# Two decoder layers with product-key experts: one split instruction per expert unit instead of two halves

## The chip, the cores and the metric

The kernel runs on one core of a Trainium2 chip. The metric is the time of one execution on the device in microseconds (us); the median over the runs is given. One more execution is recorded by the hardware profiler; its span goes from the first to the last instruction.

## The reference

A decoder of two layers on 256 tokens of width 2048, all in float32. Layer 0 mixes tokens by stick-breaking attention (16 heads), layer 1 by latent attention on one shared compressed key/value. Behind each mixer stands a product-key expert layer, which is where most of the work lies. Cut to what matters (the norms ahead of each part and the residual adds are left out):

```
q   = h @ w_q                                   # 8 heads, 2 halves of 128
s1, s2 = q . keys_1, q . keys_2                 # 128 scores per half
v1, i1 = top_k(s1, 16); v2, i2 = top_k(s2, 16)
top_sc, pos = top_k(v1[:, None] + v2[None, :], 16)
ids = i1 * 128 + i2 at pos;  g = softmax(top_sc)
act = gelu(sum_d u[ids] * h)                    # 8 * 16 experts per token of 16384
out = sum_e (g * act)_e * v[ids]_e
```

The kernel does not gather the experts: it multiplies all tokens with all 16384 rows of u, scatters the gates into a table of zeros (16384 x 256), and multiplies gate times gelu with all rows of v.

## The kernel before, in words

All weights come as one stream of 647 units of 128 x 2048 float32 values (1 MB each), in the order of `PHASE_UNITS`. For each layer's experts there are 128 units of u (called U units here; one gives the activations of 128 experts for all tokens) and 128 units of v (V units; one adds 128 experts to the outputs). SyncE loads unit n into one of four slots of `raw` as soon as unit n - 4 has been split (line 434).

To keep float32 accuracy in TensorE's fast format every unit is split: `hi` is the value rounded to fp32r, made by ScalarE (line 546, in `split_hi`), and `lo` is the rest, raw - hi, made by VectorE (line 905, in `split_lo`) or by GpSimd (line 496, in its own `split_lo`). hi and lo have four slots of 1024 columns, `HALF_SLOTS`; unit n takes two of them, slots 0 and 1 if n is even, 2 and 3 if it is odd. So each unit is split in two halves. Each half has its own events: `hi_ready[s]`, `lo_ready[s]`, and `used[s]`, which TensorE raises when it has read the half. The hi of half s waits until the unit two before has been read from that slot.

`gpsimd_takes` says which halves' lo GpSimd makes. In the expert stages: the second half of each of the first 26 U units (of which the change leaves the first two as they are); none from unit 26 to 127, while GpSimd scatters gates; and in V units slot 3 alone, which is the second half of units with an odd number. The V units start at number 208 in layer 0 and 519 in layer 1.

Every engine runs its instructions in the order in which the program gives them. The order around the change:

- ScalarE, U unit j (`peer`): hi of unit j + 2 (`LEAD` is 2), sometimes a store of activations, then the gelu of tile j (line 671), which waits for VectorE's sum of that tile.
- VectorE, U unit j: lo of unit j + 2; then the sum of tile j: a reduction (line 922) and a scaling with the row of inverse norms (line 924) that raises `a_free`; then one step of the routing for j up to 23: steps of one half (a top 16 of the scores), steps of a pair (a top 16 of 256 sums), and from tile 10 on the decoding of positions (products at line 1133, wide reductions at line 1143).
- TensorE, U unit j: waits for `a_free` of tile j - 2, whose bank it takes, then 8 matmuls of hi and 8 of lo for the first half, and 8 of lo and 8 of hi for the second (lines 1503 and 1506). Some of the first tiles carry four small matmuls of the routing (line 1626).
- V units go in groups of four with one set of coefficients. TensorE does 24 matmuls per unit (lines 1704, 1706, 1708). VectorE, behind the lo of unit t + 2: `weigh` of the next group at the group's first unit (line 1189), `coefficients_lo` at its third (line 1193). ScalarE, at the second unit, ahead of the hi: `coefficients_hi` (line 677), which waits for `weigh`. TensorE waits for `coefficients_lo` ahead of each group.

Where a unit is split today:

```
for j, s, k in halves(n0):
    if k > 0:
        act.wait_ge(used[s], k)
    half = raw[:, slot, j * HALF:(j + 1) * HALF]
    ...
        act.activation(hi[:, s, :], half, ACT.Copy).then_inc(hi_ready[s], 1)
```

Of the kernel before, what the change touches and what calls it, by code (L numbers as in the profile page):

```python
# [29 lines left out]
F32 = mybir.dt.float32  # L30
# [5 lines left out]
ALU = mybir.AluOpType  # L36
ACT = mybir.ActivationFunctionType
# [18 lines left out]
RAW_SLOTS = 4  # L56
HALF_SLOTS = 4
LEAD = 2
TILES = NKEYS
# [147 lines left out]
def build_program(nc, x, x_t, positions, stream, keys, gains, final_g, inv_freq, out):  # L207
    with ExitStack() as ctx:
# [188 lines left out]
        def halves(n0):  # L397

            for j in range(2):
                h = 2 * n0 + j  # L400
                yield j, h % HALF_SLOTS, h // HALF_SLOTS

        def gpsimd_takes(n0, s):
# [8 lines left out]
            return s % 2 == 1 if busy else s == HALF_SLOTS - 1  # L412

        def unit_done(engine, n0):

            *_, (_, s, k) = halves(n0)
            engine.wait_ge(used[s], k + 1)
# [5 lines left out]
        def _(sp):  # L423
# [6 lines left out]
            def load(n0):  # L430
                if n0 >= RAW_SLOTS:

                    for j, s, k in halves(n0 - RAW_SLOTS):
                        sp.wait_ge(lo_ready[s], k + 1)
                slot = n0 % RAW_SLOTS
                sp.dma_start(raw[:, slot, :], stream[n0]).then_inc(raw_in[slot], 16)
# [32 lines left out]
        def _(pool):  # L469
# [21 lines left out]
            def split_lo(n0):  # L491

                for j, s, k in halves(n0):
                    if gpsimd_takes(n0, s) and n0 < N_UNITS:
                        pool.wait_ge(hi_ready[s], k + 1)
                        pool.tensor_tensor(lo[:, s, :], raw[:, n0 % RAW_SLOTS, j * HALF:(j + 1) * HALF],  # L496
                                           hi[:, s, :].bitcast(F32), ALU.subtract).then_inc(lo_ready[s], 1)
# [30 lines left out]
        def _(act):  # L528
            steps = Steps(act, act_step)

            def split_hi(n0, parts=(0, 1)):
# [4 lines left out]
                if n0 == U0["rope"]:  # L536
                    act.wait_ge(rope_scaled, 1)
                for j, s, k in halves(n0):
                    if j not in parts:
# [355 lines left out]
        def _(dve):  # L895
            steps = Steps(dve, dve_step)

            def split_lo(n0, parts=(0, 1)):
                for j, s, k in halves(n0):
                    if not gpsimd_takes(n0, s) and n0 < N_UNITS and j in parts:  # L900
                        dve.wait_ge(hi_ready[s], k + 1)
                        half = raw[:, n0 % RAW_SLOTS, j * HALF:(j + 1) * HALF]
# [586 lines left out]
        def _(pe):  # L1489
            mm = pe.matmul  # L1490

            def feature_half(n0, j, ps, high_first, rows=None):

                _, s, k = list(halves(n0))[j]
                for run, high in enumerate((high_first, not high_first)):
                    pe.wait_ge((hi_ready if high else lo_ready)[s], k + 1)
                    for q in range(KT // 2):
# [23 lines left out]
            def tokens_by_columns(n0, pair, act, kt0, kt_end, width=512, k_tiles=2, middle=None):  # L1521

                for j, s, k in halves(n0):
                    pe.wait_ge(lo_ready[s], k + 1)
                    if middle:
# [69 lines left out]
            def head_products(n0, a0, act, middle=lambda j: None):  # L1595

                for j, s, k in halves(n0):
                    pe.wait_ge(lo_ready[s], k + 1)
                    middle(j)
# [59 lines left out]
            def last_columns(out0):  # L1659

                tiles = (TILES - 2, TILES - 1)
                for q in range(QUARTERS):
                    j, at = q // 2, slice(512 * (q % 2), 512 * (q % 2 + 1))
                    for t in tiles:
                        g, i = divmod(t, GROUP)
                        _, s, k = list(halves(out0 + t))[j]
                        pe.wait_ge(lo_ready[s], k + 1)
                        for c in range(NC_TOK):
# [17 lines left out]
            def peer(layer):  # L1686
# [3 lines left out]
                def out_unit(t):  # L1690
# [5 lines left out]
                    for j, s, k in halves(out0 + t):  # L1696
                        pe.wait_ge(lo_ready[s], k + 1)
                        for c in range(NC_TOK):
# [18 lines left out]
                def last_unit():  # L1717
# [3 lines left out]
                    for j, s, k in halves(out0 + t):  # L1721
                        pe.wait_ge(lo_ready[s], k + 1)
                    for c in range(NC_TOK):
# [94 lines left out]
            pe.wait_ge(a_free, idx + 1)  # L1818
            pe.wait_ge(lo_ready[s0], k0 + 1)
            for kt in range(KT):  # L1820
# [6 lines left out]
            pe.wait_ge(used[s0], k0 + 1)  # L1827
            pe.wait_ge(lo_ready[s1], k1 + 1)
            pe.sem_inc(used[s1], 1)
# [187 lines left out]
```

## Time and profile before

| | |
|---|---|
| time, median of 3 runs | 3693.86 us (3693.47 to 3694.22) |
| span of the profiled execution | 3691.7 us; the median of the runs is 2.2 us longer |
| instructions | 47266 |
| TensorE matmul, busy | 3666.4 us |
| VectorE, busy | 2159.2 us |
| ScalarE, busy | 1673.3 us |
| GpSimd, busy | 1435.9 us |
| granted TensorE clock, mean | 0.999 of full speed |

Engines: PE is TensorE's matmul and PEld its weight load, DVE is VectorE, ACT ScalarE, POOL GpSimd, SP SyncE. Matmuls are pipelined, so one matmul's duration is longer than the step from one to the next, and a merged row of many matmuls begins with the first one's start. "Idle before" is the time in which the engine did nothing ahead of an instruction, with what ended it. Times in a timeline are us from the start of the span.

### The profile page before, as it was taken

Reading aid. Unit: us, or ns where it says so; the run is one execution under the profiler, and the core shown is the slowest. Engines: PE = TensorE matmul, PEld = TensorE weight load, DVE = VectorE, ACT = ScalarE, POOL = GpSimd, SP = SyncE. Lnnn points to the kernel's source line nnn. Section 1 sums busy time; section 2 is a strip of 40 time slices with the busy share of each in tenths; the row PEclk is TensorE's granted clock in tenths of the full one; section 3 lists DMA queues with packets and bytes.
Section 4 is the critical chain, followed back from the end, with each engine's and each line's share of the span. In section 5 each row is a group of like instructions: output and inputs, shape, how many; then the busy total and the mean of one; then the engine's idle time right before and its main releaser. Section 6 shows DMA issues by size and latency. Waiting matters only on the chain.

```text
span 3691.7 us, 47266 instructions
## 1 busy us (share of the span) xinstructions
PE 3666.4 (99%) x19072; PEld 3148.9 (85%) x19072; DVE 2159.2 (58%) x3076; ACT 1673.3 (45%) x2032; POOL 1435.9 (39%) x791
## 2 busy tenths in 40 slices
PE   8999999999999999999999999999999999999998
PEld 7888888888888888888889888888888888888887
DVE  5565799666666444444456558966666654444444
ACT  4365444444444444444455544444444444444444
POOL 2211344777882222222212124478788312222221
PEclk9999999999999999999999999999999999999999
DMA  9844568998777677767754355577777776666674
GB/s 350 277 160 164 190 203 267 261 259 233 216 211 240 245 242 244 243 236 243 245 188 160 121 189 187 210 214 216 209 214 213 216 262 233 247 241 244 233 250 169
DMA packets 255433, 825.51 MB, mean 224 GB/s; under 512 B 88816, under 2 KB 154352, under 8 KB 171760
## 3 DMA queue, kind: packets, MB, share of 16 engines
q1 hardware_dynamic: 128832, 718.38, 56.1%
q10 hardware_dynamic: 52656, 103.82, 7.9%
q0 software_dynamic: 73728, 0.29, 4.4%
q8 instruction: 151, 2.47, 0.3%
q14 instruction: 66, 0.54, 0.0%
HBM read 752.94 MB, written 69.47 MB: 223 GB/s over the span
## 4 chain that ended last, share of the span: by engine, by line
PE 99%; DVE 1%; DMA 0%; ACT 0%; issue 0%; DVEq 0%; SPq 0%; ACTq 0%
PE bank L1503 32%; PE bank L1506 17%; PE bank L1704 12%; PE bank L1708 12%; PE bank L1706 12%; PE bank L1533 3%; PE bank L1535 3%; PE bank L1534 3%; PE bank L1626 0%; PE bank L1607 0%; PE bank L1608 0%; PE bank L1609 0%; PE bank L1874 0%; DVE lo L905 0%; PE bank L1875 0%; PE bank L1567 0%
## 5 line engine op out<-in xcount | busy, mean ns | idle before, releaser
L905 DVE TENSOR_TENSOR lo<-raw,hi 128x1024 fp32r<-128x1024 f32 x1015 | 1253.8, 1236 | 1348.3 <-ACT hi L546 1345.7
L546 ACT ACTIVATE hi<-raw 128x1024 fp32r<-128x1024 f32 x1278 | 1349.8, 1058 | 1339.9 <-PE bank L1708 699.8
L496 POOL TENSOR_TENSOR lo<-raw,hi 128x1024 fp32r<-128x1024 f32 x263 | 634.3, 2412 | 2029.5 <-ACT hi L546 2029.5
L1503 PE MATMUL bank<-act_t,hi 128*128 128x512 f32 x5120 | 1224.4, 391 | 10.7 <-ACT hi L546 9.6
L1503 PEld LDWEIGHTS bank<-act_t,hi 128*128 128x128 f32 x5120 | 941.5, 188 | 193.5 <-issue 9.6
L513 POOL DMA_INDIRECT w_rows<-gate,place_u x512 | 797.3, 1557 | 201.9 <-issue 151.3
L1506 PEld LDWEIGHTS bank<-act_t,lo 128*128 128x128 f32 x5120 | 659.3, 191 | 26.4 <-issue 1.4
L1506 PE MATMUL bank<-act_t,lo 128*128 128x256 f32 x5120 | 673.2, 283 | 1.1 <-DVE lo L905 1.1
L1704 PE MATMUL bank<-hi,wa 128*128 128x512 f32 x2024 | 623.2, 389 | 0.9 <-DVE stage L924 0.9
L1706 PE MATMUL bank<-lo,wa 128*128 128x512 f32 x2024 | 623.1, 389 | 0.0
L1708 PE MATMUL bank<-hi,wa 128*128 128x512 f32 x2024 | 623.0, 389 | 0.0
L1704 PEld LDWEIGHTS bank<-hi,wa 128*128 128x128 f32 x2024 | 379.8, 188 | 80.1 <-issue 1.2
L1706 PEld LDWEIGHTS bank<-lo,wa 128*128 128x128 f32 x2024 | 379.9, 188 | 78.9
L1708 PEld LDWEIGHTS bank<-hi,wa 128*128 128x128 f32 x2024 | 379.9, 188 | 78.9
L671 ACT ACTIVATE stage<-stage 128x256 f32<-128x256 f32 x256 | 106.9, 418 | 512.8 <-DVE stage L924 377.2
L922 DVE TENSOR_REDUCE bank<-bank 128x256 f32<-128x512 f32 x282 | 195.5, 693 | 9.7 <-PE bank L1503 9.7
L924 DVE TENSOR_TENSOR stage<-bank,inv_row 128x256 f32<-128x256 f32 x256 | 108.6, 424 | 8.7
L1533 PE MATMUL bank<-hi,ot_t 128*128 128x512 f32 x256 | 101.2, 395 | 1.3 <-DVE mv_tok L1000 1.3
L677 ACT ACTIVATE wa<-acts 128x1024 fp32r<-128x1024 f32 x64 | 67.2, 1051 | 73.9 <-DVE acts L1189 73.9
L1535 PE MATMUL bank<-hi,ot_t 128*128 128x512 f32 x256 | 99.8, 390 | 0.0
L1534 PE MATMUL bank<-lo,ot_t 128*128 128x512 f32 x256 | 99.7, 389 | 0.0
L1193 DVE TENSOR_TENSOR wa<-acts,wa 128x1024 fp32r<-128x1024 f32 x64 | 79.9, 1249 | 0.0
(235 smaller groups left out, 1862.7 us busy)
## 6 DMA issues: line engine op xcount, KB each, us to landing
raw<-in_stream SPq DMA_DIRECT2D x647, 1024.0 KB
w_rows<-zeros SPq DMA_DIRECT2D x64, 512.0 KB, 8.7
act_rows<-stage ACTq DMA_DIRECT2D x64, 512.0 KB
acts<-act_rows ACTq DMA_DIRECT2D x64, 512.0 KB, 4.3
w_part<-w_rows ACTq DMA_DIRECT2D x64, 512.0 KB, 5.5
w_rows<-gate,place_u POOLq DMA_INDIRECT x512
xt_in<-in_x_t SPq DMA_DIRECT2D x4, 512.0 KB, 7.9
x_res<-in_x SPq DMA_DIRECT2D x2, 1024.0 KB, 14.4
```

Source lines behind the costliest of these rows:

```text
L496: pool.tensor_tensor(lo[:, s, :], raw[:, n0 % RAW_SLOTS, j * HALF:(j + 1) * HALF], hi[:, s, :].bitcast(F32), ALU.subtract).then_inc(lo_rea ...
L513: pool.indirect_dma_start(rows, bass.IndirectOffsetOnAxis(ap=place_u[:, c, k:k + 1], axis=0), gate[:, c, k:k + 1], None, compute_op=ALU.ad ...
L546: act.activation(hi[:, s, :], half, ACT.Copy).then_inc(hi_ready[s], 1)
L905: dve.tensor_tensor(lo[:, s, :], half, hi[:, s, :].bitcast(F32), ALU.subtract).then_inc(lo_ready[s], 1)
L1503: ins = mm(ps[:], hi[:, s, at], act_t[:, kt, :, :].rearrange("p w t -> p (w t)"), start=(kt == 0), stop=(kt == KT - 1), skip_group_check=True)
L1506: ins = mm(ps[:, 0:S], lo[:, s, at], act_t[:, kt, 0, :], start=False, stop=False, skip_group_check=True)
L1533: mm(o, a_hi, w_hi, start=(kt == 0), stop=False)
L1534: mm(o, a_hi, w_lo, start=False, stop=False)
L1535: ins = mm(o, a_lo, w_hi, start=False, stop=(kt == kt_end - 1))
L1704: mm(o[:], a_hi, hi[:, s, at], start=first, stop=False)
L1706: mm(o[:], a_hi, lo[:, s, at], start=False, stop=False)
L1708: ins = mm(o[:], a_lo, hi[:, s, at], start=False, stop=last)
```

## The change

In the units of the expert stages, from the third U unit of a layer to the third from last V unit (`expert_unit`), the hi is made by one ScalarE instruction of 2048 columns over both slots, which waits until both slots have been read and raises one event. Where GpSimd makes no part of the unit's lo (`whole_lo`), VectorE makes the lo by one instruction of 2048 columns, which waits for the one hi event and raises one lo event. In expert units of which GpSimd makes the second half, lo stays in two halves, VectorE's and GpSimd's, and both wait for the one event of the whole hi. As the events are no longer raised once per half, `tally` counts per slot how often each has been raised, and every wait on them takes its count from `hi_of` and `lo_of`; the eight other places change in this way alone and are left out below.

```diff
+        def expert_unit(n0):
+            return any(U0[f"peer{k}"] + LEAD <= n0 < U0[f"peer{k}"] + 2 * TILES - LEAD for k in range(2))
+        def whole_lo(n0):
+            return expert_unit(n0) and not any(gpsimd_takes(n0, s) for _, s, _ in halves(n0))
...
+        hi_count, lo_count = tally(expert_unit), tally(whole_lo)
+        def hi_of(n0, j):
+            s, count = hi_count[n0, j]
+            return hi_ready[s], count
...
@@ GpSimd split_lo
-                        pool.wait_ge(hi_ready[s], k + 1)
+                        pool.wait_ge(*hi_of(n0, j))
@@ ScalarE split_hi
+                if expert_unit(n0):
+                    (_, s0, k), (_, s1, _) = halves(n0)
+                    act.wait_ge(used[s0], k)
+                    act.wait_ge(used[s1], k)
+                    act.activation(hi[:, s0:s1 + 1, :].rearrange("p s f -> p (s f)"), raw[:, slot, :],
+                                   ACT.Copy).then_inc(hi_ready[s0], 1)
+                    return
@@ VectorE split_lo
+                if whole_lo(n0):
+                    (_, s0, _), (_, s1, _) = halves(n0)
+                    dve.wait_ge(*hi_of(n0, 0))
+                    dve.tensor_tensor(lo[:, s0:s1 + 1, :].rearrange("p s f -> p (s f)"), raw[:, n0 % RAW_SLOTS, :],
+                                      hi[:, s0:s1 + 1, :].rearrange("p s f -> p (s f)").bitcast(F32),
+                                      ALU.subtract).then_inc(lo_ready[s0], 1)
+                    return
@@ TensorE feature_half
-                    pe.wait_ge((hi_ready if high else lo_ready)[s], k + 1)
+                    pe.wait_ge(*(hi_of if high else lo_of)(n0, j))
@@ TensorE out_unit
-                        pe.wait_ge(lo_ready[s], k + 1)
+                        pe.wait_ge(*lo_of(out0 + t, j))
```

## Rows read from the trace of the kernel before

**Rows 1.** The page, part 1: busy us of each engine (share of span) and instructions.

```profile
PE 3666.4 (99%) x19072; PEld 3148.9 (85%) x19072; DVE 2159.2 (58%) x3076; ACT 1673.3 (45%) x2032; POOL 1435.9 (39%) x791
```

**Rows 2.** Timeline, U stage of layer 0: start, us, engine, line, operation [idle before].

```profile
1102.34 1.06 ACT L546 ACTIVATE hi<-raw 128x1024 fp32r<-128x1024 f32 x1 [0.77 <-PE bank L1503]
...
1103.43 1.23 DVE L905 TENSOR_TENSOR lo<-raw,hi 128x1024 fp32r<-128x1024 f32 x1 [0.61 <-ACT hi L546]
...
1104.58 0.69 DVE L922 TENSOR_REDUCE bank<-bank 128x256 f32<-128x512 f32 x1
...
1105.30 0.42 DVE L924 TENSOR_TENSOR stage<-bank,inv_row 128x256 f32<-128x256 f32 x1
...
1105.76 0.42 ACT L671 ACTIVATE stage<-stage 128x256 f32<-128x256 f32 x1 [2.36 <-issue]
...
1106.08 1.05 ACT L546 ACTIVATE hi<-raw 128x1024 fp32r<-128x1024 f32 x1
...
1107.90 1.06 ACT L546 ACTIVATE hi<-raw 128x1024 fp32r<-128x1024 f32 x1 [0.77 <-PE bank L1503]
```

**Rows 3.** Groups by form, ACT: count, busy us, mean ns, idle before.

```profile
L728 ACT ACTIVATE row_junk<-x_res 128x2048 f32<-128x2048 f32 x2 | 3.8, 1903 | 0.0
```

**Rows 4.** Timeline at the start of layer 0's queries: POOL first, DVE second.

```profile
397.90 2.38 POOL L496 TENSOR_TENSOR lo<-raw,hi 128x1024 fp32r<-128x1024 f32 x1 [7.82 <-ACT hi L546]
397.96 3.40 DVE L905 TENSOR_TENSOR lo<-raw,hi 128x1024 fp32r<-128x1024 f32 x1
...
401.51 1.19 PE L1506 MATMUL bank<-act_t,lo 128*128 128x256 f32 x8 [1.15 <-DVE lo L905]
```

**Rows 5.** Timeline in layer 1's latent attention: DVE first, POOL second.

```profile
1995.24 1.23 DVE L905 TENSOR_TENSOR lo<-raw,hi 128x1024 fp32r<-128x1024 f32 x1
...
1995.35 3.39 POOL L496 TENSOR_TENSOR lo<-raw,hi 128x1024 fp32r<-128x1024 f32 x1 [3.04 <-ACT hi L546]
```

**Rows 6.** Timeline, routing tiles of layer 0's U stage.

```profile
532.61 1.22 DVE L905 TENSOR_TENSOR lo<-raw,hi 128x1024 fp32r<-128x1024 f32 x1
533.66 1.06 ACT L546 ACTIVATE hi<-raw 128x1024 fp32r<-128x1024 f32 x1 [1.68 <-PE bank L1503]
...
534.80 2.41 POOL L496 TENSOR_TENSOR lo<-raw,hi 128x1024 fp32r<-128x1024 f32 x1 [3.17 <-ACT hi L546]
534.82 0.74 DVE L1070 MAX8 sel_v<-cand 128x8 f32<-128x256 f32 x2
...
538.91 1.20 DVE L905 TENSOR_TENSOR lo<-raw,hi 128x1024 fp32r<-128x1024 f32 x1
539.66 1.06 ACT L546 ACTIVATE hi<-raw 128x1024 fp32r<-128x1024 f32 x1 [2.12 <-PE bank L1503]
...
541.10 0.49 DVE L1070 MAX8 top_v<-bank 128x8 f32<-128x128 f32 x2
...
543.74 1.21 DVE L905 TENSOR_TENSOR lo<-raw,hi 128x1024 fp32r<-128x1024 f32 x1
```

**Rows 7.** Groups by form, DVE: count, busy us, mean ns, idle before.

```profile
L1143 DVE TENSOR_REDUCE sel_f<-match 128x128 f32<-128x2048 f32 x8 | 31.0, 3871 | 0.0
```

**Rows 8.** Timeline, V stage of layer 0, a group's third unit.

```profile
1267.94 1.06 ACT L546 ACTIVATE hi<-raw 128x1024 fp32r<-128x1024 f32 x1 [1.60 <-PE bank L1708]
1269.04 1.23 DVE L905 TENSOR_TENSOR lo<-raw,hi 128x1024 fp32r<-128x1024 f32 x1 [1.44 <-ACT hi L546]
1270.18 1.22 DVE L1193 TENSOR_TENSOR wa<-acts,wa 128x1024 fp32r<-128x1024 f32 x1
...
1273.18 0.62 PE L1704 MATMUL bank<-hi,wa 128*128 128x512 f32 x2
1273.38 1.06 ACT L546 ACTIVATE hi<-raw 128x1024 fp32r<-128x1024 f32 x1 [1.60 <-PE bank L1708]
```

**Rows 9.** Timeline, V stage of layer 1, a group's third unit.

```profile
3108.15 1.23 DVE L905 TENSOR_TENSOR lo<-raw,hi 128x1024 fp32r<-128x1024 f32 x1 [1.55 <-ACT hi L546]
3109.30 1.22 DVE L1193 TENSOR_TENSOR wa<-acts,wa 128x1024 fp32r<-128x1024 f32 x1
```

More of the change, by code:

```diff
@@ L412, in gpsimd_takes, with tally, lo_of @@
             return s % 2 == 1 if busy else s == HALF_SLOTS - 1
+        def expert_unit(n0):
+            return any(U0[f"peer{k}"] + LEAD <= n0 < U0[f"peer{k}"] + 2 * TILES - LEAD for k in range(2))
+        def whole_lo(n0):
+            return expert_unit(n0) and not any(gpsimd_takes(n0, s) for _, s, _ in halves(n0))
+        def tally(whole):
+            counts, of = [0] * HALF_SLOTS, {}
+            for n in range(N_UNITS):
+                (_, s0, _), (_, s1, _) = halves(n)
+                for s in ((s0,) if whole(n) else (s0, s1)):
+                    counts[s] += 1
+                for j, s in enumerate((s0, s0 if whole(n) else s1)):
+                    of[n, j] = s, counts[s]
+            return of
+        hi_count, lo_count = tally(expert_unit), tally(whole_lo)
+        def hi_of(n0, j):
+            s, count = hi_count[n0, j]
+            return hi_ready[s], count
+        def lo_of(n0, j):
+            s, count = lo_count[n0, j]
+            return lo_ready[s], count
         def unit_done(engine, n0):
@@ L433, in load @@
                     for j, s, k in halves(n0 - RAW_SLOTS):
-                        sp.wait_ge(lo_ready[s], k + 1)
+                        sp.wait_ge(*lo_of(n0 - RAW_SLOTS, j))
                 slot = n0 % RAW_SLOTS
@@ L898, in split_lo @@
             def split_lo(n0, parts=(0, 1)):
+                if whole_lo(n0):
[5 more added lines that the diff above has]
+                    return
                 for j, s, k in halves(n0):
                     if not gpsimd_takes(n0, s) and n0 < N_UNITS and j in parts:
-                        dve.wait_ge(hi_ready[s], k + 1)
+                        dve.wait_ge(*hi_of(n0, j))
                         half = raw[:, n0 % RAW_SLOTS, j * HALF:(j + 1) * HALF]
@@ L1523, in tokens_by_columns @@
                 for j, s, k in halves(n0):
-                    pe.wait_ge(lo_ready[s], k + 1)
+                    pe.wait_ge(*lo_of(n0, j))
                     if middle:
@@ L1597, in head_products @@
                 for j, s, k in halves(n0):
-                    pe.wait_ge(lo_ready[s], k + 1)
+                    pe.wait_ge(*lo_of(n0, j))
                     middle(j)
@@ L1666, in last_columns @@
                         _, s, k = list(halves(out0 + t))[j]
-                        pe.wait_ge(lo_ready[s], k + 1)
+                        pe.wait_ge(*lo_of(out0 + t, j))
                         for c in range(NC_TOK):
@@ L1696, in out_unit @@
                     for j, s, k in halves(out0 + t):
-                        pe.wait_ge(lo_ready[s], k + 1)
+                        pe.wait_ge(*lo_of(out0 + t, j))
                         for c in range(NC_TOK):
@@ L1721, in last_unit @@
                     for j, s, k in halves(out0 + t):
-                        pe.wait_ge(lo_ready[s], k + 1)
+                        pe.wait_ge(*lo_of(out0 + t, j))
                     for c in range(NC_TOK):
@@ L1818, in _ @@
             pe.wait_ge(a_free, idx + 1)
-            pe.wait_ge(lo_ready[s0], k0 + 1)
+            pe.wait_ge(*lo_of(n, 0))
             for kt in range(KT):
@@ L1827, in _ @@
             pe.wait_ge(used[s0], k0 + 1)
-            pe.wait_ge(lo_ready[s1], k1 + 1)
+            pe.wait_ge(*lo_of(n, 1))
             pe.sem_inc(used[s1], 1)
```

## The prediction

> **What bounds the kernel now.** I read the page's busy times first: TensorE (PE) is busy 3666.4 us of a span of 3691.7 us [rows 1]. No edit of this change takes work from PE, so all there is to win by shorter waits is the 25.3 us of the span in which PE does nothing, and most of that lies at the two ends of the kernel, outside the expert units. The question is whether a wait appears that PE meets. So next I read the timeline of the three stages that the change touches: first halves of the experts (U units), their first 24 tiles with the routing on VectorE, and second halves (V units).
>
> In the U stage a unit takes 5.56 us (ACT hi at 1102.34 and again at 1107.90), and one chain runs through it [rows 2]: ACT hi of the second half at 1102.34, DVE lo at 1103.43, the reduction of the finished tile at 1104.58, its scaling at 1105.30, the gelu on ACT at 1105.76, and ACT's next hi at 1106.08. DVE and ACT work in program order, and gelu(j) stands ahead of the hi of tile j+3, so this is a loop. It takes 3.74 us from the second hi to the next one, and 1.82 us are left in each unit: in those the first half of the next hi runs. That half hangs on the first half-slot, which PE frees in the middle of the unit before.
>
> **What the change does to that chain (term 1).** The hi of 2048 columns waits for both half-slots, so it starts where the second half started, and the whole lo follows the whole hi. Nothing runs ahead any more. No row shows a hi copy of 2048 columns, but an ACT square of that width took 1903 ns [rows 3], against 1.06 for 1024 [rows 2]: 0.85 more. VectorE's lo of 1024 is followed by the next instruction 1.15 us after its start, and takes 1.23 against 0.42 for the 256 columns of the scaling [rows 2], 1.06 ns a column: 1.08 more for 1024 columns. Bounds: as little as 0.64 and 0.83 more (a second 1024 columns at the same rate with 0.2 to 0.25 of start-up found to be overlapped), and as much as 1.06 and 1.15 (twice the time, nothing saved). I take 0.85 and 1.07, since the wide ACT row is of the right width. The loop hi, lo, reduction, scaling, gelu, hi is then 3.74 + 0.85 + 1.07 = 5.66 us, against 5.56 that PE needs. PE's own loop (the two banks that the reduction frees) is a little shorter: after a late lo PE started 0.15 us after VectorE's end (401.51 against 397.96 + 3.40) [rows 4]. So ACT's loop sets the pace: 0.10 us per tile, for 102 tiles in each of two layers: 20 us. The bounds make it 0 (a loop of 5.21) to 80 (5.95). The saved instructions and events (one hi and one lo per unit) are inside these numbers, and worth nothing elsewhere, as ACT and DVE wait anyway. SP's load of a raw slot is released by the whole lo, some 1.9 us later than now, with four slots and over 16 us of lead: nothing.
>
> **GpSimd and VectorE at the same time (term 2).** In tiles 0 to 23 of each U stage GpSimd keeps the lo of the second half, and in V units that of every other unit. Today the two halves of hi become ready at different times, and DVE and POOL miss each other. With one event for the whole hi, both are released at the same instant. What that means the trace shows at two places. POOL started at 397.90 and took 2.38; DVE's lo started 0.06 later and took 3.40 instead of 1.23, so that it ended 1.08 after POOL [rows 4]. And DVE started at 1995.24 and took its usual 1.23; POOL came at 1995.35 and took 3.39 [rows 5]. So the subtractions run one after the other and the first keeps its turn. DVE starts 1.09 us after the start of a half hi [rows 2], POOL 1.14 after (533.66 to 534.80) [rows 6]: an idle DVE is first by 0.05 us, one that is still busy with the routing is second.
>
> Now the routing tiles. With X the start of the whole hi, POOL comes at X + 1.99. DVE, if idle, starts lo at X + 1.94, the reduction at 3.09, the scaling at 3.81, the routing step at 4.15. The step of a pair takes 4.09 (534.82 to 538.91) and a light one 2.64 (541.10 to 543.74); tiles with key products last 6.00 (533.66 to 539.66) [rows 6], the others 5.56. Behind a pair DVE is free at X + 8.24, and POOL comes in the next tile at X + 6.00 + 1.99 = 7.99: POOL is first. Then DVE's lo ends at X + 1.99 + 2.40 + 1.08 = 5.47, the reduction starts at 5.39, gelu at 6.57, and the next hi not before X + 6.89. DVE's routing begins at 6.46 and even the light step ends at 9.10, POOL comes again at 6.89 + 1.99 = 8.88: late once, late in every following routing tile. Each such tile costs 6.89 - 6.00 = 0.89 with key products and 1.33 without. I count tiles 1 to 10 (five of each kind) and four more around the two pairs of wide reductions of 3.87 us [rows 7], where the argument is the same; the decoding steps between are short and let DVE be first again. 5 x 0.89 + 9 x 1.33 = 16.4 us per layer, 33 us for both. Bounds: 0 (DVE always first) and all 24 tiles, 6 x 0.89 + 18 x 1.33 = 29, 58 us for both.
>
> **The step from U to V (term 3).** VectorE prepares the coefficients of the first V group between its last lo and scale. coefficients_lo (1.22) [rows 8] now comes behind whole lo and sum: it ends 6.5 us after the hi, PE wants it at 5.35: 1.2 us late with PE's 0.15. The last sum, behind the lo of the next unit, is 0.6 us late in layer 0 and 1.7 in layer 1 for the second half of the first V unit. 2 x 1.2 + 0.6 + 1.7 = 5 us.
>
> **V stage, layer 0 (term 4).** A unit takes 5.44 us (1267.94 to 1273.38), and hi starts 0.20 us behind PE's first matmul of the next unit (1273.18) [rows 8]. hi and lo alone take 0.20 + 1.94 + 2.30 = 4.44, and fit. But every group of four has a coefficients_lo on DVE behind the lo at its third unit. Unit numbers are even there in layer 0, so that this lo is a whole one: 0.20 + 1.94 + 2.21 + 1.22 + 0.15 = 5.72 us after PE's start, 0.28 more than a unit. 31 groups: 9 us. Bounds: 0 if the wide instructions are 0.3 shorter; 61 in the rival below where POOL is first.
>
> **V stage, layer 1 (term 5).** Here the numbers are odd, and the lo ahead of the group's two coefficient steps (weigh and coefficients_lo) is DVE's half of a unit that is shared with POOL. Today coefficients_lo starts 1.15 behind it, at 3109.30, before the hi of POOL's half is there [rows 9]. After the change DVE is first with its half, POOL waits behind it from 0.05 us later, and DVE's next subtraction or product of two SBUF tiles asks for the same turn. If POOL goes next (to X + 5.5), weigh ends at X + 6.6, the coefficients' copy on ACT (1.06, as a hi of that width) delays the next hi to X + 7.6, the whole lo of that unit ends at 7.6 + 1.94 + 2.30 = 11.84, and PE, with 0.15, starts at 12.0 instead of 10.7: 1.3 us. coefficients_lo two units later, behind POOL in the same way, adds 0.2. 31 x 1.5 = 47 us. If DVE keeps its turn for the second instruction: nothing. No row shows a hand-over with both engines waiting. I take 47, as POOL has by then waited 1.2 us.
>
> The Trainium skill (SBUF — State Buffer, section "SBUF: two separate sides") says that VectorE, with two SBUF inputs, and GpSimd share a pair of ports under an exclusive lock that goes to whoever starts first and is held for the whole instruction. On both the trace agrees: 3.40 and 3.39 us for the second [rows 4, 5]. It names no rule for two that wait; by its "starts first" POOL would be next, which is the sum with the 47 us, 3808; without it the sum is 3761.
>
> **Sum.** 20 + 33 + 5 + 9 + 47 = 114 us on a span of 3691.7. The median of the runs, 3693.86, lies 2.2 above that span, and I add the 114 to it: 3808 us.
>
> **Rivals.** (b) DVE keeps its turn in layer 1's V stage: 114 - 47 = 67, 3761. For it: back-to-back DVE instructions overlap by 0.08 us, so POOL may see no gap. (c) POOL is first even when both are released together; its lead of -0.05 is small. Then all 24 routing tiles pay (58), in layer 0's V stage the shared units at places two and four of a group come 1.33 and 0.37 late beside the 0.28 (31 x 1.98 = 61), layer 1 pays about 1.9 a group (58): 20 + 58 + 5 + 61 + 58 = 202, 3896. Against it: DVE was started first in all rows compared. (d) Not slower: the wide instructions save their start-up in full. The point is 0.1 us in the U loop and 0.28 in layer 0's V stage, so 0.3 less over both instructions than I extrapolate, and with it DVE must be ahead of POOL in the routing tiles and keep its turn. Then nothing reaches PE and the time is 3694, with no way to gain more than a few us, since PE has no idle time here. For it speaks only that no lo of 2048 columns is in the trace. (e) As (b), and the routing's lateness heals at once: 34 us, 3728.
>
> **How the numbers follow.** (a) 0.42, (b) 0.32, (c) 0.16, (d) 0.05, (e) 0.05. The likeliest is 3808. The range 3740 to 3872 holds (a) and (b) with their spreads and the lower edge of (c); (d), (e) and most of (c) are left out. A measurement of this kernel can tell some 0.2%, 7 us, from no change. Faster by more than that 0.02, within it 0.03 (both from d), slower 0.95.
>
> **What would show it.** In the U stage after the routing: hi every 5.66 us instead of 5.56, gelu followed at once by hi, PE idle about 0.1 us a tile ahead of the first matmul, released by the scaling. In the routing tiles: lo of 3.4 us beside POOL's 2.4, and tiles of 6.9. In layer 0's V stage 0.28 us of PE idle every fourth unit behind L1193's counterpart; in layer 1 coefficient steps of about 3.6 us and PE idle 1.5 us per group. I would be wrong if hi every 5.56 us stays (term 1), if POOL's instruction is the one that is stretched in routing tiles (term 2), or if weigh stays at 1.22 in layer 1 (term 5).

## The result: 4059.9 us, slower by a tenth

The changed kernel takes 4059.9 us (median of 4 runs, 4058.05 to 4060.8) against 3694.04 before (4 runs, 3693.47 to 3695.06). The ratio is 1.099, with a 95% interval of 1.0975 to 1.1006. The prediction was 3808, with a range of 3740 to 3872: the direction was right, and 252 us are missing from the sum.

The profile after, whose span is 4056.2 us, begins with the busy times, the granted clock and the chain of waits:

```profile
PE 3729.6 (92%) x19072; PEld 3126.6 (77%) x19072; DVE 2272.4 (56%) x2746; ACT 1572.1 (39%) x1528; POOL 1938.1 (48%) x791
...
PEclk9999999999995899999999999999999689999999
...
PE 45%; POOL 28%; DVE 15%; ACT 6%; issue 5%; DMA 2%; ACTq 0%; DVEq 0%; SPq 0%; POOLq 0%
```

PE falls from 99% [rows 1] to 92%. It runs as many instructions, and the granted clock falls once in each layer (the 5 and the 6 of the PEclk line). GpSimd is busy for 502 us more with the same 791 instructions, and the chain runs through it for 28% of the span. No term of the prediction holds that. The waits of PE (line waited for, total us, times, longest) say how the time is lost:

```profile
PE bank L1546 <- DVE stage L967: 261.8, 34, 114.4
PE bank L1747 <- DVE lo L938: 32.0, 31, 1.3
```

The first row has a longest wait of 114.4 us, and two such waits make most of its sum: one per layer. The second row is layer 1's V stage (term 5). The time of each stage, from the gelus that bound it:

| stage | before | after | more | predicted |
|---|---|---|---|---|
| up to the first gelu of layer 0 | 499.7 | 503.0 | 3.3 | none |
| U tiles 0 to 24, both layers | 276.9 | 317.2 | 40.3 | 33 (term 2) |
| U tiles 24 to 122, both: the waits ahead of tile 122 | 0 | 229.1 | 229.1 | none |
| the same tiles, the rest | 1091.1 | 1112.1 | 21.0 | 20 (term 1) |
| tiles 122 to 127, both | 53.8 | 60.2 | 6.4 | 5 (term 3) |
| V stage of layer 0 and what follows it | 1065.4 | 1081.1 | 15.7 | 9 (term 4) |
| V stage of layer 1 and the end | 704.8 | 753.5 | 48.7 | 47 (term 5) |

Now the stages one by one. First the U stage after the routing, timeline of layer 0 after (start, us, engine, line, operation, idle before):

```profile
764.10 1.92 ACT L571 ACTIVATE hi<-raw 128x2048 fp32r<-128x2048 f32 x1
764.40 1.55 POOL L542 DMA_INDIRECT w_rows<-gate,place_u  x1 [0.30 <-issue]
...
766.05 2.29 DVE L938 TENSOR_TENSOR lo<-raw,hi 128x2048 fp32r<-128x2048 f32 x1 [2.31 <-ACT hi L571]
766.25 3.51 POOL L542 DMA_INDIRECT w_rows<-gate,place_u  x1 [0.30 <-issue]
...
768.26 0.69 DVE L965 TENSOR_REDUCE bank<-bank 128x256 f32<-128x512 f32 x1
...
768.99 0.42 DVE L967 TENSOR_TENSOR stage<-bank,inv_row 128x256 f32<-128x256 f32 x1
769.45 0.42 ACT L707 ACTIVATE stage<-stage 128x256 f32<-128x256 f32 x1 [3.43 <-DVE stage L967]
769.46 1.69 PEld L1546 LDWEIGHTS bank<-act_t,hi 128*128 128x128 f32 x8 [0.25 <-DVE stage L967]
769.77 1.90 ACT L571 ACTIVATE hi<-raw 128x2048 fp32r<-128x2048 f32 x1
770.07 1.55 POOL L542 DMA_INDIRECT w_rows<-gate,place_u  x1 [0.30 <-issue]
```

The loop of term 1 is there: hi, lo, reduction, scaling, gelu, hi in 5.67 us, with PE waiting for the scaling. But look at GpSimd between them. Its scatter of the gates is one indirect DMA (a transfer that takes its rows from a list of indices) after another, 256 per layer. The one issued at 764.40 takes 1.55 us. The one issued at 766.25, while a lo runs, takes 3.51: it ends 1.42 us behind the lo's end (766.05 + 2.29). Two of them fit in a tile instead of three: behind the lo's end come 1.42 us of the one that was held, 0.30, 1.55 and 0.30, 3.57 in all, but the next lo starts 5.67 - 2.29 = 3.38 us behind it. So the third is issued 0.2 us into that lo and is held again. The kernel before shows what that has to be compared with; these rows did not stand ahead of the prediction (GpSimd's groups with count, busy us and mean ns; then timelines, at the end of layer 0's scatter with tile 122's gelu):

```profile
L513 POOL DMA_INDIRECT w_rows<-gate,place_u x512 | 797.3, 1557 | 201.9 <-issue 151.3 <-DMA w_rows<-gate,place_u 45.3 <-DVE gate L1160 5.3
```

```profile
1134.23 1.55 POOL L513 DMA_INDIRECT w_rows<-gate,place_u  x1 [0.30 <-issue]
1136.09 1.56 POOL L513 DMA_INDIRECT w_rows<-gate,place_u  x1 [0.30 <-issue]
...
1183.69 0.42 ACT L671 ACTIVATE stage<-stage 128x256 f32<-128x256 f32 x1 [2.36 <-DVE stage L924]
```

The scatter began at 635.4 and ended at 1137.65, so 256 DMAs had until 1183.69 and were 46 us early: up to (1183.69 - 635.4) / 256 = 2.14 us a DMA nobody would wait. Before, the mean step is 1.96 us. After, it is 2.83 up to tile 121, half of 5.67. And this is the end of layer 0's scatter after:

```profile
1327.39 1.55 POOL L542 DMA_INDIRECT w_rows<-gate,place_u  x1 [0.30 <-issue]
1330.64 0.33 ACTq L696 DMA_DIRECT2D acts<-act_rows  x1
...
1332.55 0.42 ACT L707 ACTIVATE stage<-stage 128x256 f32<-128x256 f32 x1 [118.05 <-issue]
...
1338.21 1.78 PEld L1546 LDWEIGHTS bank<-act_t,hi 128*128 128x128 f32 x5 [114.82 <-DVE stage L967]
```

ScalarE loads the first group of coefficients ahead of gelu 122 (line 696, in `load_group`), and that waits for all scatters of the layer. So gelu 122, the next hi, VectorE and PE stop for about 115 us. With VectorE still, each DMA takes 1.55 again. The waits for the scatter are put down to "issue" and to "DVE stage" in the two rows; that GpSimd is the cause is read from the ACTq row, which starts 1.7 us behind the end of its last DMA.

The groups of after that answer to [rows 2, 3, 8, 9] (count, busy us, mean ns):

```profile
L571 ACT ACTIVATE hi<-raw 128x2048 fp32r<-128x2048 f32 x504 | 963.5, 1912 | 649.1 <-PE bank L1751 623.4
L542 POOL DMA_INDIRECT w_rows<-gate,place_u x512 | 1151.1, 2248 | 198.6 <-issue 151.3
L525 POOL TENSOR_TENSOR lo<-raw,hi 128x1024 fp32r<-128x1024 f32 x263 | 782.7, 2976 | 1895.1 <-ACT hi L571 1224.2
L1236 DVE TENSOR_TENSOR wa<-acts,wa 128x1024 fp32r<-128x1024 f32 x64 | 147.3, 2301 | 0.0
L1232 DVE TENSOR_TENSOR acts<-acts,w_part 128x1024 f32<-128x1024 f32 x64 | 146.1, 2283 | 0.0
```

The routing tiles of after, to be compared with [rows 6]:

```profile
534.91 2.40 POOL L525 TENSOR_TENSOR lo<-raw,hi 128x1024 fp32r<-128x1024 f32 x1 [4.48 <-ACT hi L571]
...
535.14 3.25 DVE L948 TENSOR_TENSOR lo<-raw,hi 128x1024 fp32r<-128x1024 f32 x1
...
539.82 1.90 ACT L571 ACTIVATE hi<-raw 128x2048 fp32r<-128x2048 f32 x1
...
541.80 2.39 POOL L525 TENSOR_TENSOR lo<-raw,hi 128x1024 fp32r<-128x1024 f32 x1 [4.48 <-ACT hi L571]
...
542.14 2.66 DVE L1142 TENSOR_TENSOR cand<-top_v 128x256 f32<-128x256 f32 x2
```

GpSimd is first, VectorE's lo takes 3.25, and the tile 6.89 (GpSimd at 534.91 and 541.80), as argued. The last row was not foreseen: the sums for the top 16 of 256 (`cand`) have two SBUF inputs too. There are two of them in the row; the first waits for GpSimd's lo, and together they take 2.66 us. Such a tile lasts 7.54.

The V stage of layer 0, a group's third unit, to be compared with [rows 8]:

```profile
1511.77 2.29 DVE L938 TENSOR_TENSOR lo<-raw,hi 128x2048 fp32r<-128x2048 f32 x1 [3.30 <-ACT hi L571]
...
1513.98 1.22 DVE L1236 TENSOR_TENSOR wa<-acts,wa 128x1024 fp32r<-128x1024 f32 x1
...
1515.25 0.30 PEld L1747 LDWEIGHTS bank<-hi,wa 128*128 128x128 f32 x2 [0.54 <-DVE wa L1236]
```

And of layer 1, to be compared with [rows 9]:

```profile
3505.46 1.23 DVE L948 TENSOR_TENSOR lo<-raw,hi 128x1024 fp32r<-128x1024 f32 x1 [1.09 <-ACT hi L571]
3505.50 3.43 POOL L525 TENSOR_TENSOR lo<-raw,hi 128x1024 fp32r<-128x1024 f32 x1 [7.44 <-ACT hi L571]
...
3506.60 3.42 DVE L1236 TENSOR_TENSOR wa<-acts,wa 128x1024 fp32r<-128x1024 f32 x1
```

Here is the hand-over of which no row of before told: VectorE's lo ends at 3506.69, GpSimd has been waiting, and VectorE's next product of two SBUF tiles comes behind GpSimd and takes 3.42 instead of 1.22.

### The profile page after: what moved, and what is told of

The parts are those of the page before. It is cut to its first block, busy times and chain, and to the rows that moved or that the text cites. A ratio compares the mean times of both kernels' runs of the same rounds, so it can differ in the third digit from the quotient of the medians.

```text
span 4056.2 us, 46432 instructions
## 1 busy us (share of the span) xinstructions
PE 3729.6 (92%) x19072; PEld 3126.6 (77%) x19072; DVE 2272.4 (56%) x2746; ACT 1572.1 (39%) x1528; POOL 1938.1 (48%) x791
## 3 DMA queue, kind: packets, MB, share of 16 engines
q8 instruction: 151, 2.47, 0.2%
## 4 chain that ended last, share of the span: by engine, by line
PE 45%; POOL 28%; DVE 15%; ACT 6%; issue 5%; DMA 2%; ACTq 0%; DVEq 0%; SPq 0%; POOLq 0%
POOL w_rows L542 28%; PE bank L1747 8%; PE bank L1749 7%; PE bank L1751 7%; PE bank L1546 7%; ACT hi L571 5%; DVE lo L938 4%; PE bank L1549 4%; DVE lo L948 3%; PE bank L1576 3%; PE bank L1578 3%; PE bank L1577 3%; DVE acts L1232 3%; DMA w_rows<-gate,place_u 2%; DVE wa L1236 1%
## 5 line engine op out<-in xcount | busy, mean ns | idle before, releaser
L525 POOL TENSOR_TENSOR lo<-raw,hi 128x1024 fp32r<-128x1024 f32 x263 | 782.7, 2976 | 1895.1 <-ACT hi L571 1224.2
L1546 PE MATMUL bank<-act_t,hi 128*128 128x512 f32 x5120 | 1259.9, 397 | 273.0 <-DVE stage L967 261.8
L938 DVE TENSOR_TENSOR lo<-raw,hi 128x2048 fp32r<-128x2048 f32 x330 | 756.5, 2292 | 1109.9 <-ACT hi L571 1109.9
L1546 PEld LDWEIGHTS bank<-act_t,hi 128*128 128x128 f32 x5120 | 925.5, 189 | 505.8 <-DVE stage L967 323.4
L542 POOL DMA_INDIRECT w_rows<-gate,place_u x512 | 1151.1, 2248 | 198.6 <-issue 151.3
L571 ACT ACTIVATE hi<-raw 128x2048 fp32r<-128x2048 f32 x504 | 963.5, 1912 | 649.1 <-PE bank L1751 623.4
L948 DVE TENSOR_TENSOR lo<-raw,hi 128x1024 fp32r<-128x1024 f32 x355 | 481.4, 1359 | 494.6 <-ACT hi L571 322.3
L582 ACT ACTIVATE hi<-raw 128x1024 fp32r<-128x1024 f32 x270 | 285.0, 1060 | 370.1 <-PE bank L1578 143.2
L1236 DVE TENSOR_TENSOR wa<-acts,wa 128x1024 fp32r<-128x1024 f32 x64 | 147.3, 2301 | 0.0
L1232 DVE TENSOR_TENSOR acts<-acts,w_part 128x1024 f32<-128x1024 f32 x64 | 146.1, 2283 | 0.0
```

The costliest lines, as they stand in the source:

```text
L542: pool.indirect_dma_start(rows, bass.IndirectOffsetOnAxis(ap=place_u[:, c, k:k + 1], axis=0), gate[:, c, k:k + 1], None, compute_op=ALU.ad ...
L571: act.activation(hi[:, s0:s1 + 1, :].rearrange("p s f -> p (s f)"), raw[:, slot, :], ACT.Copy).then_inc(hi_ready[s0], 1)
L938: dve.tensor_tensor(lo[:, s0:s1 + 1, :].rearrange("p s f -> p (s f)"), raw[:, n0 % RAW_SLOTS, :], hi[:, s0:s1 + 1, :].rearrange("p s f -> ...
L948: dve.tensor_tensor(lo[:, s, :], half, hi[:, s, :].bitcast(F32), ALU.subtract).then_inc(lo_ready[s], 1)
L1232: dve.tensor_tensor(acts[g % 2][:], acts[g % 2][:], w_part[g % 2][:], ALU.mult).then_inc(weighted, 1)
L1546: ins = mm(ps[:], hi[:, s, at], act_t[:, kt, :, :].rearrange("p w t -> p (w t)"), start=(kt == 0), stop=(kt == KT - 1), skip_group_check=True)
```

## The experiments

**The theory** for the missing 229 us: a lo of VectorE, which reads two SBUF tiles, holds back each indirect DMA that GpSimd issues while it runs, as it holds back GpSimd's own lo; one long lo per tile then lets two DMAs through instead of three. **The rival**: the DMAs are late by their later start and the slower tiles, or by the DMA queues, and the long lo is only beside them.

Each kernel ran once, beside the kernel before, which took 3694.79 us with e1 to e4, 3694.24 with e5 to e8 and 3693.64 with e9 to e12.

**e1: hi in halves, lo whole.**

```diff
-        hi_count, lo_count = tally(expert_unit), tally(whole_lo)
+        hi_count, lo_count = tally(lambda n: False), tally(whole_lo)
...
-                if expert_unit(n0):          # in ScalarE's split_hi
+                if False:
...
+                    dve.wait_ge(*hi_of(n0, 1))   # VectorE's whole lo
```

> One half of the change alone: hi stays in two halves with two events, lo is one instruction of 2048 columns that waits for both. Lock theory (a scatter DMA on GpSimd needs, near its start, the turn that a VectorE subtraction of two SBUF tiles keeps for its whole length, so that one lo of 2.29 us lets two DMAs through per tile instead of three): the U tile is back at 5.57 us and routing and V stages cost nothing (no event that releases VectorE and GpSimd together), but the 256 scatters of a layer go at two per tile, some 2.8 us each, and ScalarE still waits about 110 us per layer for the last of them: 3915 to 3935 us. Rival (the scatters are late because the tiles got longer and started later, whatever the form of lo): scatters at 1.86 us, no wait, 3694 to 3705 us.

3976.8 us. The wait ahead of tile 122 is all there (a step of 120.4 us to it) with DMAs 2.9 us apart, and routing and V stages cost some 3 us together. The miss of some 50 us is the U tile: 5.81 us instead of 5.57. The timeline shows why:

```profile
802.18 0.42 ACT L707 ACTIVATE stage<-stage 128x256 f32<-128x256 f32 x1 [3.50 <-DVE stage L968]
...
802.51 1.99 ACT L582 ACTIVATE hi<-raw 128x1024 fp32r<-128x1024 f32 x2
...
804.60 2.29 DVE L939 TENSOR_TENSOR lo<-raw,hi 128x2048 fp32r<-128x2048 f32 x1 [2.45 <-ACT hi L582]
...
807.99 0.42 ACT L707 ACTIVATE stage<-stage 128x256 f32<-128x256 f32 x1 [3.50 <-DVE stage L968]
```

The whole lo makes the gelu so late that both halves of the next hi stand behind it: the loop of term 1 again, with 2.09 us from the first hi to the lo (802.51 to 804.60) in the place of 1.95 (764.10 to 766.05).

**e2: hi whole, lo in halves.**

```diff
-            return expert_unit(n0) and not any(gpsimd_takes(n0, s) for _, s, _ in halves(n0))   # whole_lo
+            return False and not any(gpsimd_takes(n0, s) for _, s, _ in halves(n0))
```

> The other half of the change alone: one hi of 2048 columns with one event, lo in halves (VectorE makes two of 1024 back to back in tiles 26 to 127). Lock theory: GpSimd's DMA gets its turn between the two lo's, three DMAs per tile, so that the scatters end before tile 122 and the two waits of about 115 us are gone; the U tile gets some 0.08 us longer than 5.67 (one more start-up on VectorE), routing (20 us per layer) and layer 1's V stage (about 49 us) cost what they cost in the changed kernel: 3835 to 3860 us. Rival: the wait stays, 4060 to 4080 us.

3837.6 us. The DMAs are 2.05 us apart in the mean in layer 0 and 2.08 in layer 1, three in a tile of 5.72 with some waits between, and layer 0's scatter ends 41 us ahead of tile 122. As long a lo in two instructions lets GpSimd in between; in one it doesn't.

**e3: as long an instruction of one input.**

```diff
+                    if any(U0[f"peer{k}"] + SCATTER_AT <= n0 < U0[f"peer{k}"] + TILES for k in range(2)):
...
+                            dve.tensor_reduce(lo[:, s0:s1 + 1, :]..., raw[:, n0 % RAW_SLOTS, :].unsqueeze(2), AX.X, ALU.add)...
+                        return
```

> The changed kernel, but in U units 26 to 127 VectorE's lo of 2048 columns is a reduction over one element, which reads one SBUF tile (raw) and not two; lo is then raw itself, so this leaves out the subtraction there. Same number of columns, same waits. Lock theory: an instruction with one SBUF input does not hold GpSimd up, scatters go at 1.86 us each, no wait for them, 3820 to 3840 us with U tiles of some 5.67 us. Rival that a long VectorE instruction or the later tiles as such delay the scatters: 4050 to 4065 us.

3826.9 us. Timeline of layer 0:

```profile
767.97 2.29 DVE L940 TENSOR_REDUCE lo<-raw 128x2048 fp32r<-128x2048 f32 x1 [2.34 <-ACT hi L571]
768.18 1.55 POOL L542 DMA_INDIRECT w_rows<-gate,place_u  x1 [0.30 <-issue]
...
770.03 1.55 POOL L542 DMA_INDIRECT w_rows<-gate,place_u  x1 [0.30 <-issue]
```

The DMA is issued 0.21 us behind the start of VectorE's 2.29 us, as at 766.25 above, and takes 1.55 instead of 3.51. Length and place are the same; what differs is the operation, a sum of one input instead of a difference of two. The scatter starts as late as in the changed kernel (660.7 and 658.7), a tile is as long (5.67), and the same 256 DMAs go through the same queue, so the rival falls.

The traces also speak for the second SBUF input and against the kind of operation. The scaling of a tile is a TENSOR_TENSOR like the lo, but one of its inputs is `bank`, which lies in PSUM (TensorE's output memory). In the fourteen traces 30 DMAs begin 0.05 to 0.20 us into a scaling. Held like the others they would take 1.65 to 1.79 us, and none takes more than 1.55.

**e4: every second scatter left out** (the counts that wait for them are halved too).

```diff
-                        for k in range(TOPK * h, TOPK * (h + 1)):
+                        for k in range(TOPK * h, TOPK * (h + 1), 2):
```

> The changed kernel with every second scatter left out (128 per layer instead of 256). Both theories say that the wait of ScalarE ahead of tile 122 goes; what it tells is the price: 128 DMAs at 2.84 us are 364 us, done well before tile 122, so the time is that of all my other terms and no more: 3694 + 46 (routing) + 20 (U loop) + 5 + 12 + 49 (V stages) = 3826, within 8. If the time lies over 3845, the wait was not all of the 229 us that I put down to it.

3828.3 us. The DMAs stay 2.84 us apart, and the wait is gone because there are half as many. So the wait is a matter of count times step, and the 232 to 233 us that e3 and e4 take away are what it costs in full, the lower clock behind it included.

**e5: the gelu one tile later** (on e4).

```diff
-                    gelu(j)
+                    if j:
+                        gelu(j - 1)
...
+                gelu(TILES - 1)
```

> The kernel of e4 (every second scatter left out, so that nothing waits for GpSimd), and in it gelu(j) is issued one tile later, behind the hi of tile j+4's second half rather than ahead of j+3's wide hi's successor, so that ACT's next hi no longer stands behind the gelu of the tile just summed. Theory (term 1): the 5.68 us of a U tile are the loop ACT hi, DVE lo, reduction, scaling, gelu, hi. With the gelu out of the loop a tile takes what PE's two banks allow, 5.57 to 5.61, and the time falls from e4's 3828 by 0.07 to 0.11 x some 200 tiles, to 3806 to 3815. Rival: the tile is paced by what frees the two half-slots or the banks, and gelu's place is of no account: 5.68 stays, 3826 to 3830.

3808.2 us, a number of the theory, but not for its reason: a tile stays at 5.68 us. What fell is the routing, 148.2 us from the first gelu to tile 24 instead of 160.0. The timeline shows what holds the tile now:

```profile
909.14 1.92 ACT L571 ACTIVATE hi<-raw 128x2048 fp32r<-128x2048 f32 x1 [3.55 <-PE bank L1548]
...
911.09 2.29 DVE L940 TENSOR_TENSOR lo<-raw,hi 128x2048 fp32r<-128x2048 f32 x1 [2.41 <-ACT hi L571]
...
914.51 1.70 PEld L1548 LDWEIGHTS bank<-act_t,hi 128*128 128x128 f32 x8 [0.34 <-DVE stage L969]
...
918.26 3.54 PEld L1548 LDWEIGHTS bank<-act_t,hi 128*128 128x128 f32 x16
...
920.51 1.92 ACT L571 ACTIVATE hi<-raw 128x2048 fp32r<-128x2048 f32 x1 [3.58 <-PE bank L1548]
```

hi waits for PE, which must have read the second half-slot of the unit two before; PE waits for VectorE's scaling. hi, lo, reduction and scaling (5.37 us) and PE's tile up to its last high matmul (6.0) make 11.37 us for two tiles: 5.685 each. There are two loops of nearly one length, and e5 opened one.

**e6: routing tiles in halves.**

```diff
-            return any(U0[f"peer{k}"] + LEAD <= n0 < ...
+            return any(U0[f"peer{k}"] + SCATTER_AT <= n0 < ...
```

> The changed kernel, but in tiles 0 to 23 of each U stage hi and lo are issued in halves as before; the wide ones begin at tile 24. Theory (term 2): the late routing tiles cost some 20 us in each layer (first gelu to tile 24: 138.5 instead of 158.6), and nothing else shifts: the scatters begin and tile 122 comes 20 us earlier alike, so the wait ahead of tile 122 stays at about 115 us. 4015 to 4023. Rival: the routing's lateness only moved time that the wait for the scatters would have cost anyway (tile 122 is released by the scatters, and these by a start that the routing does not set): 4055 to 4062.

4016.2 us, 43.7 less: the routing's own cost, and the waits are as long as before (120.4 and 120.0 us steps).

**e7: the other parity in layer 1's V stage.**

```diff
+            if U0["peer1"] + TILES <= n0:      # gpsimd_takes
+                return s == 1
```

> The changed kernel, but in V units of layer 1 GpSimd takes its half of the even units instead of the odd ones, as it has it in layer 0, so that the lo ahead of weigh and coefficients_lo is a whole one of VectorE's with no GpSimd beside it. Theory (terms 4 and 5): weigh and coefficients_lo then take 1.22 in layer 1 as in layer 0, and V's cost falls from 48.7 to about 16 us: 4022 to 4030. Rival: the layer 1 V units are late because of what else differs between the layers (the output's transfers, the last stage), and the parity is of no account: 4056 to 4062.

4022.4 us. The V stage of layer 1 costs 12.6 us instead of 48.7, and coefficients_lo takes 1218 ns in the mean.

**e8: GpSimd behind VectorE's half.**

```diff
                         pool.wait_ge(*hi_of(n0, j))
+                        if expert_unit(n0):
+                            pool.wait_ge(*lo_of(n0, 0))
```

> The changed kernel, but in an expert unit that GpSimd shares, it waits for VectorE's half of the lo before it starts its own, so that the two never ask for the turn together. Theory of who is first (term 2): a routing tile is late because GpSimd's lo is ahead of VectorE's. With VectorE ahead of it, its lo takes 1.23 and a routing tile 5.6 to 6.1, about 18 us less in each layer; in layer 1's V stage GpSimd then comes between lo and weigh less surely, and weigh may stay at 3.4. 4018 to 4024 if it does, 3970 to 3980 if weigh falls to 1.2. Rival: the routing tiles are late because GpSimd's half (2.4 us) behind the whole hi is late by itself, whoever is first: then GpSimd comes 1.1 us later still, and the time is 4065 to 4090.

3970.6 us, 89 less. From first gelu to tile 24 it is 139.8 us (before: 138.5), and layer 1's V stage takes what it took before the change (704.7 and 704.8). The group of coefficients_lo:

```profile
L1238 DVE TENSOR_TENSOR wa<-acts,wa 128x1024 fp32r<-128x1024 f32 x64 | 79.4, 1241 | 0.0
```

With one more wait on GpSimd the two no longer ask for the turn together, and terms 2 and 5 are gone but for 1.3 us a layer; the late first gelu (503.3) stays.

**e9: wide instructions in V units alone** (on e8).

```diff
-            return any(U0[f"peer{k}"] + LEAD <= n0 < ...      # expert_unit
+            return any(U0[f"peer{k}"] + TILES <= n0 < ...
```

> The kernel of e8 (GpSimd behind VectorE's half), with the wide instructions in V units alone; U tiles are issued in halves as before the change. Theory: of the changed kernel's 366 us only the V stage's share that e8 leaves is to be seen, term 4 and the little that is left of term 5: 10 to 30 us over 3694, 3704 to 3724, and no wait ahead of tile 122. Rival: the V stage is late because of what the late U stage hands over to it (the clock that fell in the wait for the scatters): then it is 3694 to 3698.

3710.8 us: terms 3 and 4 by themselves. Tiles 122 to 127 cost 4.9 us, layer 0's V stage 12.5, and layer 1's nothing. PEld's group charges coefficients_lo with 16.9 us, 0.54 for each of 31 waits, of which PE makes up a part in the unit behind:

```profile
L1749 PEld LDWEIGHTS bank<-hi,wa 128*128 128x128 f32 x2024 | 377.1, 188 | 99.0 <-DVE wa L1238 16.9 <-issue 5.7
```

**e10: lo of U tiles in halves** (on e8).

```diff
+            if any(U0[f"peer{k}"] + LEAD <= n0 < U0[f"peer{k}"] + TILES for k in range(2)):   # whole_lo
+                return False
```

> The kernel of e8, but the low part of U tiles in halves (e2's edit beside e8's); the high part stays wide. If the terms add up: e8's 3970.6 less the two waits for the scatters (229) and 8 more for e2's tile of 5.72 instead of 5.68: 3740 to 3758. Rival (they share time, so that one cure takes what the other would have): 3765 to 3800.

3747.6 us. **e11: e3's edit and e8's together.**

> The kernel of e8 with e3's low part in U tiles 26 to 127 (leaves the subtraction out there: a sum over one element of one input, of the same 2048 columns). If the terms add up, 3970.6 less 233: 3732 to 3745, which leaves terms 1 and 4 alone, at about 40 us together. Rival as for e10: 3755 to 3790.

3738.5 us. In both the terms add up. What is left in e11 is 44.9 us: 22.5 in the U tiles (terms 1 and 3), 12.4 in layer 0's V stage, and 10 about the first tiles of both layers.

**e12: e5 with hi in halves again**, by e1's edits.

> The kernel of e5 (half of the scatters left out, gelu one tile later) with the high part in halves again; the low part stays whole. Theory after e5: a U tile is held to 5.67 us by two loops of nearly one length, ACT's through the gelu and one over two tiles through the half-slots (PE's last high matmul of a unit, hi of the unit after next, lo, reduction, scaling, PE's next tile to its last high matmul: 11.37 us). Moving the gelu opened the first alone. The high part in halves shortens the second by 0.85 us, to some 10.5 us for two tiles, so a tile falls to PE's own 5.56 to 5.58 and the time to 3694 to 3706. Rival: one whole low part in VectorE's order is enough to hold the tile at 5.65 or more, as it did in e1 (5.81): 3712 to 3745.

3697.0 us, and a tile of 5.567, PE's own pace. With both loops open a whole lo costs a tile nothing; what it costs the scatters does not show, as half of them are left out here. Of the versions that compute everything none is faster than the kernel before; the best, e9, is 17 us slower.

## Why the prediction was wrong

**The step that failed** is the one on the U tiles, in term 1. It followed ACT, VectorE and PE, and of GpSimd it said nothing there; the shared turn stands in term 2 alone: "In tiles 0 to 23 of each U stage GpSimd keeps the lo of the second half, and in V units that of every other unit." In tiles 24 to 127 GpSimd makes none, but it issues 256 DMAs, and a DMA needs the turn as well. The term to be added: 256 x (2.83 - 2.14) = 177 us a layer, if nothing changed; as VectorE stops in the wait and the DMAs go on at 1.86, it is 115. It could have been priced from the trace of before: the scatter's 46 us of spare time stood there, and so did the hold itself, in rows like these (timeline of layer 0 before):

```profile
828.83 1.23 DVE L905 TENSOR_TENSOR lo<-raw,hi 128x1024 fp32r<-128x1024 f32 x1 [1.44 <-ACT hi L546]
829.00 2.47 POOL L513 DMA_INDIRECT w_rows<-gate,place_u  x1 [2.94 <-DMA w_rows<-gate,place_u]
```

This DMA, issued 0.17 us into a lo of 1.23, takes 2.47 and ends 1.41 us behind it. It is rare there: three DMAs of 1.86 fill a tile of 5.57, and once they run in step with it they start beside the short lo's or near their ends. Only 9 of 512 took over 1.7 us, so the mean of 1557 ns hides it.

The prediction asked what each edit costs on the engines that it names, and not who else shares what they take longer of.

The Trainium skill (SBUF — State Buffer, section "SBUF: two separate sides") says that a DMA issued from GpSimd's queue needs the shared pair of ports to write its descriptors and is starved while VectorE runs an operation in one of its two-port modes, but that a `tensor_tensor` did not stall a DMA when this was tried. Here the measurement decides otherwise: an fp32 subtraction with two SBUF inputs holds an indirect DMA (1.55 us to 3.51), and a sum of one input does not (e3). The prediction drew on the same section for the subtractions of the two engines. What the section says of DMAs would not have led it to this wait; the trace of before could have.

**Term 1** was right in size, 0.107 us a tile for 0.10 (21.0 us over 196 tiles), with hi at 1.91 (0.85 more) and lo at 2.21 to the next instruction (1.06 more). It took PE's loop for a little shorter; e5 shows that the loop over the half-slots is as long, 5.685. So the size would have come out the same without the loop through the gelu that the term was reckoned from, and that part of the hit is luck.

**Term 2** had the mechanism: GpSimd first, tiles of 6.89, late once and late in every routing tile up to the decoding. It gave 33 and measured 43.7 (e6). The price of the third kind of tile, 7.54 by the wait of `cand`, was left out, and so were the first gelu (3.3 us later) and the tile behind it (8.30 instead of 6.28).

**Term 3** was 5; tiles 122 to 127 cost 4.9 us in e9, 1.9 in e4, where the tiles ahead of them are late already, and 6.4 in the changed kernel, where PE comes out of the wait at its lower clock (the last point below). No run shows the clock's part by itself.

**Term 4** was 9 and measured 12.5 (e9; e7 has 12.6 in layer 1), 0.40 a group. The chain was right: from PE's first matmul of the unit (1509.54) 0.28 to hi, then 1.95, 2.21, 1.22 and 0.05 to the next unit's start, 5.71 for the predicted 5.72. But it was taken from matmul to matmul, and PE's weight load starts 0.22 us ahead of the first matmul ([rows 8] hold the matmuls alone). Behind a wait both start together (1515.25), so the 0.22 is lost as well, and some of it is made up in the next unit. The other 3.2 us of the table's row lie behind the V stage: from its last matmul to layer 1's first gelu it is 368.8 us before and in e6, and 372.0 in the changed kernel. They are the late first gelu of layer 1, like the 3.3 of the table's first row.

**Term 5** gave 47 and measured 48.7. Taking GpSimd as next was the right choice against rival (b): weigh and coefficients_lo take 3.42 there. The other rivals fell with it: (c), since VectorE is first in V units, (d) and (e) by every stage.

Without the missing term the sum of the measured stages is 3694 + 135 = 3829; e3 and e4, which take only the scatters' part away, measured 3827 and 3828. The prediction's own terms came to 114 of these 135; most of the rest is what term 2 left out.

## What to carry over

When an instruction is made longer, list every user of what it holds, DMAs that GpSimd issues included, not only the engines whose work is edited. For each producer that is ahead of its consumer work out the pace at which its spare time is used up (here 2.14 us a DMA); a change of pace far from any edit is free up to that point and expensive behind it. Read the longest duration in a group beside the mean: before the change the DMAs' was 2472 ns against 1557, and that was the hold. And an experiment that hits its number can do so for another reason: look for the quantity that the theory moves (here the tile's 5.68), not for the total.

## What the runs showed of the hardware

- An indirect DMA of GpSimd issued 0.20 us into a subtraction of 2.29 us ends 1.42 us behind it, against 1.55 in all when nothing is in its way. In the changed kernel this holds for each of the 190 DMAs that begin between 0.05 us behind a lo's start and 0.14 us ahead of its end: 189 end 1.41 to 1.43 us behind the lo, the first of layer 0 1.59. In all fourteen traces 1722 DMAs begin so, and none ends earlier than 1.41 us behind. DMAs that begin at most 0.04 us behind a lo's start are not held, so the turn is given away in the first 0.05 us of a DMA. What the DMA needs it for was not tried.
- When both engines wait for the turn, it goes to GpSimd, even against a VectorE whose instructions follow each other without a gap (3506.60: 3.42 us). In layer 1's V stage weigh and coefficients_lo both show it in 31 of 32 groups.
- Behind the wait of 115 us PE runs at a lower clock. It has stood idle since 1223.8 (1338.21 - 114.40). In most of the wait its granted clock is at the lower of its two levels (0.58 in the mean from 1210 to 1320, 0.5 being 1.2 GHz); the first 8 high matmuls then took 3.78 us, and 12 us later 8 took 2.00. The window (us, busy of PE, PEld, DVE, ACT and POOL, granted clock, DMA share, GB/s) and timeline of PE after:

```profile
1210.00:1320.00 110.00, 13.81 (x78) 11.46 (x76) 5.53 (x6) 2.23 (x2) 91.24 (x58) 0.58 0.29 24
```

```profile
1338.21 3.78 PE L1546 MATMUL bank<-act_t,hi 128*128 128x512 f32 x8 [114.40 <-DVE stage L967]
...
1350.14 2.00 PE L1546 MATMUL bank<-act_t,hi 128*128 128x512 f32 x8
```
